# The final affine of a two-layer decoder trunk, moved from VectorE and GpSimd to VectorE, TensorE and ScalarE

**Trace summary.** How to read it: one execution, slowest core, us unless ns; L and a number is a source line. 1 busy time by engine, 2 the same in 40 slices (tenths; PEclk the granted TensorE clock), 3 DMA queues, 4 the chain that set the end, 5 groups by cost and what they waited for, 6 DMA issues and landing times.

```text
span 3093.1 us, 46726 instructions
## 1 busy us (share of the span) xinstructions
PE 3004.9 (97%) x16182; PEld 2552.2 (83%) x16182; DVE 2061.5 (67%) x3164; ACT 1453.2 (47%) x1967; POOL 146.2 (5%) x200
## 2 busy tenths in 40 slices
PE   6999999999999999999999999999999999999996
PEld 5888888888788888888878888888878888888885
DVE  5999766665665555555699986666667555565556
ACT  4556554544444444444455655454444444444442
POOL 5000011110000000000000000000000000000002
PEclk9999999999999999999999999999999999999998
DMA  8556567675555555555555556767755555555553
GB/s 275 158 152 166 151 182 198 176 202 207 203 179 191 187 190 190 174 187 181 186 145 153 153 151 178 199 171 195 229 169 185 183 190 184 189 176 189 184 190 123
DMA packets 672969, 562.16 MB, mean 182 GB/s; under 512 B 20760, under 2 KB 637568, under 8 KB 671872
## 3 DMA queue, kind: packets, MB, share of 16 engines
q1 hardware_dynamic: 668688, 548.48, 58.5%
q10 hardware_dynamic: 4208, 12.74, 1.1%
HBM read 552.78 MB, written 8.39 MB: 181 GB/s over the span
## 4 chain that ended last, share of the span: by engine, by line
PE 84%; DVE 7%; ACT 3%; issue 2%; POOL 1%; DMA 1%; ACTq 1%; DVEq 0%; POOLq 0%
PE banks L1452 23%; PE banks L1465 19%; PE banks L1453 11%; PE banks L1466 9%; PE banks L1474 5%; PE banks L1475 5%; PE banks L1476 5%; DVE lo L981 3%; PE banks L1741 2%; ACT hi L641 2%; PE banks L1742 1%; DVE hh L1417 1%; DVE hh L1413 1%; ACT pt L939 1%; DVE st L1132 1%
## 5 line engine op out<-in xcount | busy, mean ns | idle before, releaser
L981 DVE TENSOR_TENSOR lo<-raw,hi 128x1024 fp32r<-128x1024 f32 x1016 | 1214.6, 1238 | 277.7 <-ACT hi L641 248.1
L641 ACT ACTIVATE hi<-raw 128x1024 fp32r<-128x1024 f32 x884 | 890.1, 1051 | 356.3 <-PE banks L1476 236.1
L1465 PE MATMUL banks<-xs,hi 128*128 128x512 f32 x2816 | 1001.8, 400 | 9.5 <-DVE lo L981 7.0
L1452 PE MATMUL banks<-xs,hi 128*128 128x512 f32 x2544 | 909.0, 401 | 3.1 <-DVE lo L981 1.7
L1466 PE MATMUL banks<-xs,lo 128*128 128x256 f32 x2816 | 790.7, 281 | 0.0
L1453 PE MATMUL banks<-xs,lo 128*128 128x256 f32 x2544 | 713.8, 281 | 0.0
L1465 PEld LDWEIGHTS banks<-xs,hi 128*128 128x128 f32 x2816 | 531.2, 189 | 144.1 <-DVE lo L981 17.7
L1452 PEld LDWEIGHTS banks<-xs,hi 128*128 128x128 f32 x2544 | 478.7, 188 | 128.4 <-issue 10.7
L1466 PEld LDWEIGHTS banks<-xs,lo 128*128 128x128 f32 x2816 | 534.0, 190 | 0.8
L1453 PEld LDWEIGHTS banks<-xs,lo 128*128 128x128 f32 x2544 | 481.4, 189 | 0.2
L1474 PE MATMUL banks<-hi,hT 128*128 128x512 f32 x704 | 276.6, 393 | 8.1 <-DVE lo L981 8.1
(11 more groups left out here) (213 smaller groups left out, 2830.6 us busy)
## 6 DMA issues: line engine op xcount, KB each, us to landing
raw<-in_ffn_w_gate_up SPq DMA_DIRECT2D x176, 1024.0 KB, 5.1
raw<-in_w_in SPq DMA_DIRECT2D x160, 1024.0 KB, 7.5
raw<-in_ffn_w_down SPq DMA_DIRECT2D x88, 1024.0 KB, 5.3
raw<-in_w_o SPq DMA_DIRECT2D x32, 1024.0 KB, 5.4
raw<-in_mem_w_kv SPq DMA_DIRECT2D x16, 1024.0 KB, 5.6
raw<-in_sb_w_out SPq DMA_DIRECT2D x32, 512.0 KB, 4.1
raw<-in_ssm_w_out SPq DMA_DIRECT2D x32, 256.0 KB, 4.4
raw<-in_mem_w_out SPq DMA_DIRECT2D x32, 256.0 KB, 4.8
```

Source lines behind the costliest of these rows:

```text
L641: act.activation(hi[:, hl_slot(ph, c, h), :], raw[:, slot, h * HALF:(h + 1) * HALF], ACT.Copy).then_inc(hi_ready, 1)
L981: dve.tensor_tensor(lo[:, s, :], raw[:, slot, h * HALF:(h + 1) * HALF], hi[:, s, :].bitcast(F32), ALU.subtract).then_inc(lo_ready, 1)
L1452: pe.matmul(dst[:, :], hi[:, s, w], x_t[:, k0 + k, :], start=first and k == 0, stop=False)
L1465: pe.matmul(bank[base + j], hi[:, s, w], xs[:, k, :], start=k == 0, stop=False)
```

**Starting point.**

| what | before |
|---|---|
| median of three runs | 3092.76 us |
| the profiled execution, its time | 3094.86 us |
| its span | 3093.1 us |
| PE busy | 3004.9 us (97%) |
| DVE busy | 2061.5 us (67%) |
| ACT busy | 1453.2 us (47%) |
| POOL busy | 146.2 us (5%) |
| mean granted TensorE clock | 0.990 |

**Computes.**

```python
for l in range(DEPTH):                                   # 2
    ...
    x = _layer_norm(DN_ALPHA * x + mix_out, ln1_g[l], ln1_b[l])
    gate_up = jnp.einsum('bld,df->blf', x, ffn_w_gate_up[l])
    f_gate, f_up = jnp.split(gate_up, 2, axis=-1)
    ffn_out = jnp.einsum('blf,fd->bld', jax.nn.silu(f_gate) * f_up, ffn_w_down[l])
    x = _layer_norm(DN_ALPHA * x + ffn_out, ln2_g[l], ln2_b[l])

def _layer_norm(x, g, b):
    mu = jnp.mean(xf, axis=-1, keepdims=True)
    var = jnp.mean(jnp.square(xf - mu), axis=-1, keepdims=True)
    return (xf - mu) * lax.rsqrt(var + LN_EPS) * g + b
```

**Patch.** The final affine is formed in another way. For six of the eight pieces VectorE does one operation, (y - mean) g. TensorE first puts the bias into the piece's bank of PSUM, as a product of the identity with the broadcast bias row, and then adds the product of a diagonal matrix that holds 1/std with the piece. ScalarE builds the two diagonal matrices and copies the six banks to `rows`. VectorE does the other two pieces alone, in two operations each. GpSimd does nothing there. In the last turn of the feed-forward part the sums of chunk 9 and the splits of chunk 11 alternate, with the statistics of those sums behind them. The last of the 14 small operations, whose result the final affine doesn't use, is left out for the last norm.

```diff
+        under = sb("under", [P, 12 * T], stack=region)
+        diag = sb("diag", [P, TT, P], stack=region)
...
-        DVE_PIECES = [(0, 0), (0, 1), (0, 2), (0, 3), (1, 3)]
-        POOL_PIECES = [(1, 0), (1, 1), (1, 2)]
+        PE_PIECES = [(0, 0, 4), (0, 1, 5), (0, 2, 6), (0, 3, 7), (1, 0, 0), (1, 1, 1)]
+        DVE_PIECES = [(1, 2), (1, 3)]
...
@@ SyncE
+            for j, (m, c, _) in enumerate(PE_PIECES):
+                sp.wait_ge(act_affine, j + 1)
+                sp.dma_start(out[0, m * P:(m + 1) * P, 512 * c:512 * c + 512], piece(rows, m, c)).then_inc(stored, 16)
             for j, (m, c) in enumerate(DVE_PIECES):
-                if j < len(POOL_PIECES):
-                    mp, cp = POOL_PIECES[j]
-                sp.wait_ge(dve_affine, 2 * j + 2)
+                sp.wait_ge(dve_affine, len(PE_PIECES) + 2 * j + 2)
                 sp.dma_start(out[0, m * P:(m + 1) * P, 512 * c:512 * c + 512], piece(rows, m, c)).then_inc(stored, 16)
...
@@ GpSimd
-            pool.wait_ge(gb_in, 32)
-            pool.wait_ge(ln_step, LN_STEPS * 2 * DEPTH)
-            for j, (m, c) in enumerate(POOL_PIECES):
-                y = piece(rows, m, c)
-                pool.tensor_scalar(y, y, mv[:, m, 0:1], rv[:, 1, m:m + 1], ALU.subtract, ALU.mult
-                                   ).then_inc(pool_affine, 1)
...
@@ ScalarE
+            act.wait_ge(ln_step, LN_STEPS * 2 * DEPTH - 1)
+            for m in range(TT):
+                act.activation(diag[:, m, :], ident[:], ACT.Copy, scale=rv[:, 1, m:m + 1]).then_inc(diag_ready, 1)
+            for j, (m, c, b) in enumerate(PE_PIECES):
+                act.wait_ge(pe_affine, j + 1)
+                act.activation(piece(rows, m, c), bank[b], ACT.Copy).then_inc(act_affine, 1)
...
@@ VectorE, norm(l, which)
+                if v == 2 * DEPTH - 1:
+
+                    def scaled(m, c):
+                        y = piece(rows, m, c)
+                        dve.scalar_tensor_tensor(out=y, in0=y, scalar=mv[:, m, 0:1], in1=piece(raw, 0, c),
+                                                 op0=ALU.subtract, op1=ALU.mult).then_inc(dve_affine, 1)
+
+                    dve.wait_ge(gb_in, 32)
+                    for j, (m, c, _) in enumerate(PE_PIECES):
+                        scaled(m, c)
+                    for j, (m, c) in enumerate(DVE_PIECES):
+                        scaled(m, c)
+                        dve.wait_ge(dve_affine, len(PE_PIECES) + 2 * j + 1)
+                        y = piece(rows, m, c)
+                        dve.scalar_tensor_tensor(out=y, in0=y, scalar=rv[:, 1, m:m + 1], in1=piece(raw, 1, c),
+                                                 op0=ALU.mult, op1=ALU.add).then_inc(dve_affine, 1)
+                    return
                 lnk(dve.scalar_tensor_tensor(out=rv[:, 4, :], in0=mv[:, :, 0], scalar=-1.0, in1=r, op0=ALU.mult,
                                              op1=ALU.mult))
                 assert k[0] == LN_STEPS
...
@@ VectorE, ffn_turn
                         if last and c == 9:
-                            split_next("FF", l, i, 10)
+                            row = [(m, 0, banks[:, 4 + 2 * m:6 + 2 * m, :],
+                                    (half_done, chunk_no("FF", l, i, 9) * 2 + (2 + HALF_CREDIT))) for m in range(TT)]
+                            for h in range(2):
+                                lo_half(PHASES["FF"][1][11], hl_slot("FF", 11, h), h,
+                                        chunk_no("FF", l, i, 10) * 2 + (2 + h))
+                                add_rows(*row[h])
+                            for m in range(TT):
+                                row_stats(m, 0, 2, sums_no("FF", l, i, m))
...
@@ TensorE, behind the last product
+            pe.wait_ge(gb_in, 32)
+            at = sums_no("FF", DEPTH - 1, 10, 0)
+            for j, (m, c, b) in enumerate(PE_PIECES):
+                pe.wait_ge(rows_out, at + (2 if b >= 4 else 3 + b))
+                pe.matmul(bank[b], ident[:], piece(raw, 1, c), start=True, stop=False)
+            for j, (m, c, b) in enumerate(PE_PIECES):
+                pe.wait_ge(diag_ready, m + 1)
+                pe.wait_ge(dve_affine, j + 1)
+                pe.matmul(bank[b], diag[:, m, :], piece(rows, m, c), start=False, stop=True).then_inc(pe_affine, 1)
```

More of the change, by code:

```diff
@@ L210, in trunk @@
         region = ExitStack()
+        under = sb("under", [P, 12 * T], stack=region)
+        diag = sb("diag", [P, TT, P], stack=region)
+        region.close()
+        region = ExitStack()
         xf = sb("xf", [P, 4, T], stack=region)
@@ L269, in trunk @@
         gb_in, stored = sem("gb_in"), sem("stored")
-        dve_affine, pool_affine = sem("dve_affine"), sem("pool_affine")
+        dve_affine, diag_ready = sem("dve_affine"), sem("diag_ready")
+        pe_affine, act_affine = sem("pe_affine"), sem("act_affine")
         def bias_col(l, tile):
@@ L1051, in norm @@
                 assert k[0] == LN_STEPS
[L1052 to L1062, removed]
                 ph, i, c = ("U", 0, 0) if which else ("FF", 0, 0)
@@ L1129, in add_rows, with row_stats @@
                 if stats:
-                    dve.wait_ge(rows_out, stats[0] + 1)
-                    for j in range(src.shape[1]):
-                        dve.bn_stats(st[:, m, n // 512 + j, :], y[:, 512 * j:512 * j + 512]).then_inc(stats_done, 1)
+                    row_stats(m, n, src.shape[1], stats[0])
+            def row_stats(m, n, count, before):
+                dve.wait_ge(rows_out, before + 1)
+                for j in range(count):
+                    dve.bn_stats(st[:, m, n // 512 + j, :], rows[:, m, n + 512 * j:n + 512 * j + 512]
+                                 ).then_inc(stats_done, 1)
             def last_sums(ph, l, i, c, base, scale=1.0):
@@ L1428, in ffn_turn @@
                                 last_sums("FF", l, i, 11, 0)
-                            else:
+                            elif not last:
                                 for m in range(TT):
@@ L1432, in ffn_turn @@
                                     add_rows(m, 1024 * nn, banks[:, b:b + 2, :],
-                                             (half_done, chunk_no("FF", l, i, c) * 2 + (2 + HALF_CREDIT)),
-                                             (sums_no("FF", l, i, m),) if last else ())
+                                             (half_done, chunk_no("FF", l, i, c) * 2 + (2 + HALF_CREDIT)))
                 ffn_turn(0, True, False)
```

**After the run.** The kernel needs nearly the same time, 0.37% less.

The changed kernel takes 3080.44 us in the median of 14 runs (3071.26 to 3089.36), the kernel before 3092.85 us in the median of 14 (3080.45 to 3100.90). The ratio is 0.9963, with a 95% interval of 0.9951 to 0.9976. That is 11.4 us less (0.0037 of 3092.85), between 7.4 and 15.2 us: faster, by less than half a per cent.

The account below looks back on a forecast made before the run. The prediction took a serial tail of about 25 us, ended by GpSimd's three affine pieces, as the bound. VectorE and ScalarE ending near 3079, plus store issue, 2.4 us to land and 0.7 us, gave 3083 us, range 3074 to 3090.

Parts of the forecast that it names:

- The main cause: Final affine before the change: GpSimd's three pieces set the end of the span, 7.2 us after VectorE's five.
- The order of the sums: Last feed-forward turn: the last sum can't start before TensorE's last product, so reordered sums and statistics give at most 0.2 us.
- the dropped step: Last norm's statistics chain: leaving out one small operation gives at most another 0.2 us.
- The affine on VectorE: Final affine: VectorE starts at about 3071.7, runs ten operations at 0.77 us each and ends at about 3079.4.
- TensorE and ScalarE: Final affine: 512-column products take about 0.86 us, six for bias until 3072.6, six more to about 3078, ScalarE's copy 0.6 us.
- The clock: TensorE's clock in the tail: it stays up if the six bias products follow the last product without a pause.
- Its way to the other side: Tail at half clock: twelve products of 1.7 us end at 3088, the span up to 3094 us; slower had chance 0.02.
- The last stores: End of the span: the last store needs its issue, 2.4 us to land and about 0.7 us to the end.
- The base of the sum: Whole kernel: positions in the profiled run before, whose span ends at 3093.1 us, lead to a new end at 3083.0.
- The range: Whole kernel: 3074 to 3090 us, widened downwards for one earlier time of 3080.45, 12 us under the median, unexplained.

**Why the prediction was right, and which of its terms were off.**

The prediction was 3083 us, 10 us less than before, in a range of 3074 to 3090, and called a change of less than half a per cent. The median is 3080.44 us against 3092.85, the ratio 0.9963 (0.9951 to 0.9976), 11.4 us less. "Tail" below is the time from the start of TensorE's last product for the sums to the end of the span.

**The main cause.** GpSimd's three pieces set the end of the kernel before: nine operations in one chain, over 17.05 us, which ended 7.2 us after VectorE's five pieces. The tail was 26.04 us before and is 15.54 after the change. With all eight pieces on VectorE and nothing of the affine on GpSimd or TensorE it was 19.34 us, so GpSimd's absence alone gives 6.70 us of the gain: 5.36 in the affine, and 1.34 at the end, where before the stores of VectorE's last two pieces stood behind that of GpSimd's last. The other 3.80 us come with the rest of the change. The new affine is 4.73 us shorter than sixteen operations on VectorE (6.96 for 11.69 us). The earlier sum and the dropped last step of the statistics chain give 0.37 us, and 1.30 us are lost again at the end, where three stores queue up instead of one.

**The order of the sums.** The prediction gave the reordered sums and statistics at most 0.2 us, since the last sum can't start before TensorE's last product, and the dropped step another 0.2. The trace shows 0.20 and 0.17 us. With the old order put back alone, the last sum started 0.62 us behind the last product where it was 0.42, and the tail was 15.80 us for 15.54.

**The affine on VectorE.** It was to run ten operations of 0.77 us from start to start, 7.7 us in all. This term was mis-sized: they took 6.96 us. Seven operations that don't depend on each other took 4.72 us, 0.67 us from start to start; only where an operation uses the result of the one before is it 0.78. The prediction had taken the pace of an operation with GpSimd idle beside it, and that was right: ten had taken 9.85 us beside GpSimd.

**TensorE and ScalarE.** Products of 512 columns were put at 0.86 us from a pair with 256 columns (four records before, from 1834.02 us to the next product at 1834.88; the 1.02 us of their row run to the end of the last). They took 0.88 and 0.90 us (5.31 and 5.39 us for six each), and show as two records each. VectorE's pieces came faster than that, so TensorE's pace set ScalarE's copies, 0.86 us apart. The Trainium skill, FP8 and Floating Point Precision, section "TensorE Precision Notes", says that true float32 makes four passes through the array. At one column a cycle and 2.4 GHz, four passes of 512 columns are 4 * 512 / 2.4 = 853 ns, an estimate from this page; the trace, with 0.88 and 0.90 us, agrees within 6%. The prediction had VectorE and ScalarE both end near 3079, 12 us into the tail. That was right in kind: they ended at 3065.56 and 3065.52, 11.60 and 11.56 us into it. The bias products lie beside the statistics chain and cost nothing: with and without them the first diagonal product starts 0.9 us behind VectorE's first affine operation.

**The clock.** The prediction held that it stays up if the bias products follow the sums without a pause, and it stayed at 1.00 until the products were done. It had read a fall to half in the kernel before; there the clock's mean over 3065 to 3072 us was 0.83, made up of 1.00 until 3069 and 0.50 from 3070 on. The fall came behind TensorE's last product, which ended at 3067.45, and cost nothing. Its way to the other side, twelve products at half speed and 3094 us, didn't come about. With the bias products left out TensorE was idle for 5.15 us, the granted clock fell to 0.50 and the diagonal products took 7.88 us for 5.39, which made the tail 2.50 us longer. So the danger was real. How long twelve products would have stayed slow was not run; of the six, the last already ran with the clock at 1.00 again. The Trainium skill, TensorE: Matmul & The Clock Gate, section "What's actually happening", gives the clock two levels, 1.2 and 2.4 GHz, and nothing between; the windows agree, with 0.50 and 1.00 in the settled ones and 0.92 and 0.87 in those in which it changed.

**The last stores.** The prediction took one issue, 2.4 us to land and 0.7 us to the end, 3.6 us. This term was mis-sized too: it is 3.94 us, as three stores, ScalarE's last piece and VectorE's two, are issued one behind another, where with a single one left it was 2.64. With VectorE 0.7 us faster than put and the stores 0.3 us slower, the tail came to 15.54 us, where the prediction amounts to 3083.0 - 3067.1 = 15.9. That the two errors have opposite signs is luck.

**The base of the sum.** The prediction added up positions in one profiled run, whose span is 3093.1 us and whose time is 3094.86, and gave the end of the new span as the time. The span is 1.8 us under the time, and that run lay 2.1 us over the median of 3092.76; that the two nearly cancel is luck as well.

**The range.** It was widened downwards for a run at 3080.45 us that the profile of before did not explain. Such a spread is there after the change too: single runs go from 3071.26 to 3089.36 us. The profiled runs show one cause ahead of the tail, a loop that runs at one of two paces (see the last section), worth up to 12.8 us of it. That it makes the spread of the runs without a profile is likely and not shown.

**What to carry to other kernels.**

In a serial tail, look first for the engine that ends last, and count its operations at the pace that they have beside the others. Two engines that hinder one another can be slower than one: here one piece on GpSimd cost VectorE 2.3 us and saved it 1.5. Look also at the order of the stores: a finished piece whose store stands behind a late one goes out late, before the change by 9 and 8 us for VectorE's last two. Work that an engine can do ahead, such as the bias products here, delays nothing, and on TensorE it also kept the clock up for what followed. When single runs spread by more than the change is worth, compare the stretch that the change touches, from one fixed instruction, and take the ratio from many runs.

**What the runs showed of the hardware that had not been expected.**

**VectorE and GpSimd.** With one piece on GpSimd, VectorE's 128x512 operations with two inputs from SBUF took 1.75 and 1.63 us instead of 0.75 while a TENSOR_TENSOR of GpSimd ran, and each ended 0.55 us after it. Beside GpSimd's TENSOR_SCALAR they took 0.74 to 1.14 us. It goes both ways: GpSimd's TENSOR_TENSOR takes 1.59 to 1.71 us when it starts beside a VectorE operation and 1.26 alone, and its TENSOR_SCALAR 2.56 to 3.02 us beside VectorE and 2.07 alone. The timeline of the kernel before shows one beside VectorE's last operation and three alone (VectorE is through at 3081.92 us):

```profile
3081.33 1.71 POOL L627 TENSOR_TENSOR rows<-rows,raw 128x512 f32<-128x512 f32 x1
3083.12 1.26 POOL L629 TENSOR_TENSOR rows<-rows,raw 128x512 f32<-128x512 f32 x1
3084.36 2.07 POOL L624 TENSOR_SCALAR rows<-rows,mv,rv 128x512 f32<-128x512 f32 x1
3086.52 1.26 POOL L627 TENSOR_TENSOR rows<-rows,raw 128x512 f32<-128x512 f32 x1
```

The Trainium skill, SBUF — State Buffer, section "SBUF: two separate sides", says that a VectorE operation with two SBUF inputs and a GpSimd operation that reads SBUF exclude each other on a shared pair of ports for the whole instruction. The trace agrees for TENSOR_TENSOR of GpSimd. For TENSOR_SCALAR it doesn't: with one piece on GpSimd, VectorE went on during its 2.57 us (2.07 alone), with operations with two SBUF inputs that took 0.75, 1.14 and 0.74 us, 0.39 us lost in all. There the measurement decides. Why the two kinds of GpSimd operation differ stays open.

**Two paces of one loop.** The gate stage, a loop of 15 turns in each layer that the change leaves alone, runs at one of two paces for the whole loop, at a granted clock of 1.00 in both. GpSimd's cast marks its turns. Before, in the first layer:

```profile
430.39 1.39 POOL L614 CAST mT<-acc 128x256 f32 x1 [19.55 <-DVE acc L1331]
...
452.99 1.39 POOL L614 CAST mT<-acc 128x256 f32 x1 [19.55 <-DVE acc L1331]
```

After:

```profile
429.10 1.39 POOL L616 CAST mT<-acc 128x256 f32 x1 [19.12 <-DVE acc L1339]
...
451.30 1.38 POOL L616 CAST mT<-acc 128x256 f32 x1 [19.13 <-DVE acc L1339]
```

A turn takes 22.60 us or 22.20 us (22.61 and 22.19 over more turns). From its first cast to its last the loop takes 338.15 or 331.74 us. The profiled run before had the slower pace in both layers and the one after the faster in both: 2 * (338.15 - 331.74) = 12.8 of the 13.1 us by which they differ ahead of the tail. Nothing ties the pace to the change, as edited versions of either kernel ran at both within one run. With all pieces on VectorE, and with the old order of sums, the first layer ran at the slower pace and the second at the faster; without the bias products, and with one piece on GpSimd, it was the other way round. That is six loops of each pace in six traces. What sets it stays open; no run here was made for it. The paces aren't the whole difference between traces either: the stretch between the two loops took 1176.8 to 1179.9 us.
